# Grouping TensorE's steps in twos in a gated hybrid encoder layer on eight cores

## The edit

In the pairs, two own steps (tiles k and k+1, k even) are followed by two window steps; the side work of both stands ahead. In `c_g` and `x_c`, two own steps are followed by their two halo steps, and the slots of both tiles are given back only behind the halo steps. In `g_c`, `b_g` and `o0`, two own steps are followed by two `mix_h`, and in `v_a0` the four `mix_h` stand as two twos. The order of the loads, the ring, the other engines' programs and all arithmetic stay.

```diff
-    MIX_H_AT = {name: {k: [k] for k in range(KT)} for name in ("g_c", "b_g")}
-    MIX_H_AT["v_a0"] = {4 + 2 * j: [j] for j in range(BESIDE_V)}
-    MIX_H_AT["o0"] = {k: [BEFORE_O + k] for k in range(KT // 2)}
+    MIX_H_AT = {name: {k: [k - 1, k] for k in range(1, KT, 2)} for name in ("g_c", "b_g")}
+    MIX_H_AT["v_a0"] = {5 + 2 * j: [j, j + 1] for j in range(0, BESIDE_V, 2)}
+    MIX_H_AT["o0"] = {k: [BEFORE_O + k - 1, BEFORE_O + k] for k in range(1, KT // 2, 2)}
...
-            def halo_step(name, k, moving):
-
+            def halo_step(name, k):
+
+                moving = raw[:, slot_of("solo", name, k), :]
...
                     if name in WITH_HALO:
-                        done = halo_step(name, k, moving)
-                    if name not in HALF_LOADS or k % 2 == 1:
+                        if k % 2 == 1:
+                            halo_step(name, k - 1).then_inc(own_done, 1)
+                            halo_step(name, k).then_inc(own_done, 1)
+                    elif name not in HALF_LOADS or k % 2 == 1:
                         done.then_inc(own_done, 1)
...
-                for k in range(KT):
-                    pair_side(i, k)
-                    if i == 0 and k % 2 == 0:
-
-                        pe.wait_ge(*read_of("xT", k // 2))
-                    if k == 0 and i > 0:
+                for k2 in range(KT // 2):
+                    both = (2 * k2, 2 * k2 + 1)
+                    for k in both:
+                        pair_side(i, k)
+                    if i == 0:
+
+                        pe.wait_ge(*read_of("xT", k2))
+                    if k2 == 0 and i > 0:
                         pe.wait_ge(*own_acc_read(("q_b", "c_g", "q_a")[i - 1]))
-                    pe.wait_ge(*arrived("own", i, k))
-                    own_step(acc_own, own_T[:, k, :], raw[:, slot_of("own", i, k), :], k == 0, k == KT - 1) \
-                        .then_inc(own_done, 1)
-                    if k == 0 and i > 0:
+                    for k in both:
+                        pe.wait_ge(*arrived("own", i, k))
+                        own_step(acc_own, own_T[:, k, :], raw[:, slot_of("own", i, k), :], k == 0, k == KT - 1) \
+                            .then_inc(own_done, 1)
+                    if k2 == 0 and i > 0:
                         pe.wait_ge(win_read_act, i)
                         pe.wait_ge(win_read_dve, i)
                         if i == AFTER_PAIR + 1:
                             pe.wait_ge(halo_read, 1)
-                    pe.wait_ge(*split_done(i, k))
-                    window_step(i, k).then_inc(win_done, 1)
+                    for k in both:
+                        pe.wait_ge(*split_done(i, k))
+                        window_step(i, k).then_inc(win_done, 1)
```

## The program it belongs to

```python
h  = rms(x) * norm1_g
P  = h @ w_in                      # q,k,v of A; q,k,v of B; bg,cg,xc of C
A  = chunked attention, 16 heads of 128, own 64-token chunk + 8 before, rel. bias, QK-norm
B  = differential attention, 8 heads, block-causal by chunk, QK-norm, sub-norm per head
C  = bg * conv3(cg * xc)           # causal, depthwise
g_A, g_B, g_C = sigmoid(h @ w_gate + b_gate)
x  = x + (g_A*A + g_B*B + g_C*C) @ w_o
x  = x + relu(rms(x) @ w_mlp1)**2 @ w_mlp2
```

## Where the time went without the edit

| | |
|---|---|
| median of 3 runs | 1007.17 us (1007.06 to 1009.99) |
| the profiled execution | 1004.95 us |
| its span on the slowest core (0) | 1003.4 us |
| spans of the 8 cores | 997.3 to 1003.4 us |
| PE busy | 892.4 us, 89% of the span |
| ACT, DVE, POOL busy | 202.7, 160.2, 32.0 us |
| moved by DMA | 323.57 MB, mean 322 GB/s |
| chain that ended last | PE 69%, DMA 28%, ACT 1% |

### Its profile

The page is one execution under the profiler, slowest core; times in us unless marked ns, Lnnn a source line. Parts: engine busy times, 40 slices in busy tenths (PEclk is TensorE's granted clock), DMA queues, the critical chain, the costliest instruction groups (busy, mean ns, idle before and its releaser), DMA issues.

```text
span 1003.4 us, 11180 instructions; the slowest of 8 cores (997.3 to 1003.4 us)
## 1 busy us (share of the span) xinstructions
PE 892.4 (89%) x4332; PEld 409.1 (41%) x4332; DVE 160.2 (16%) x210; ACT 202.7 (20%) x448; POOL 32.0 (3%) x21
## 2 busy tenths in 40 slices
PE   3999999999999999899999999998877787666666
PEld 1555555323555555223446546655322222121121
DVE  2332322103322222203011302100100000000000
ACT  2242542321524522612120110100000000000000
POOL 0000100110000100100001200000000000000000
PEclk9999999999999999999999999999888888999999
DMA  8999999999999989989999999999999999999997
GB/s 255 344 346 333 341 297 337 342 335 312 309 321 330 318 287 311 302 256 314 314 295 324 336 346 341 305 299 336 338 351 334 341 345 347 336 344 346 335 342 252
DMA packets 46571, 323.57 MB, mean 322 GB/s; under 512 B 5036, under 2 KB 6188, under 8 KB 7736
## 3 DMA queue, kind: packets, MB, share of 16 engines
q1 hardware_dynamic: 46520, 322.86, 96.0%
HBM read 322.57 MB, written 0.26 MB: 322 GB/s over the span
## 4 chain that ended last, share of the span: by engine, by line
PE 69%; DMA 28%; ACT 1%; issue 1%; DVE 0%; SPq 0%; DVEq 0%; ACTq 0%
DMA raw<-weights_dram 28%; PE acc_own L364 21%; PE acc_win L364 8%; PE acc_win L388 7%; PE acc_win L389 6%; PE acc_win L390 6%; PE acc_win L500 4%; PE side L484 3%; PE acc_win L377 3%; PE side L485 2%; PE side L486 2%; PE side L401 2%; PE acc_own L500 1%; PE side L458 1%; PE side L511 1%; PE side L520 1%
## 5 line engine op out<-in xcount | busy, mean ns | idle before, releaser
L364 PE MATMUL acc_own<-raw,own_h 128*64 128x512 f32 x896 | 219.5, 611 | 7.0 <-DMA raw<-weights_dram 5.5
L364 PE MATMUL acc_win<-raw,kT 128*64 128x512 f32 x512 | 136.7, 658 | 51.6 <-DMA raw<-weights_dram 51.0
L973 DVE TENSOR_TENSOR w_lo<-raw,w_hi 128x1024 fp32r<-128x1024 f32 x64 | 78.2, 1225 | 223.9 <-ACT w_hi L712 223.9
L388 PE MATMUL acc_win<-w_hi,hT_hi 128*128 128x512 f32 x256 | 108.8, 425 | 2.9 <-DVE w_lo L973 2.9
L712 ACT ACTIVATE w_hi<-raw 128x1024 fp32r<-128x1024 f32 x64 | 67.2, 1054 | 195.1 <-PE acc_win L390 150.1
L364 PEld LDWEIGHTS acc_own<-raw,own_h 128*64 128x64 f32 x896 | 56.2, 138 | 114.1 <-issue 112.8
L389 PE MATMUL acc_win<-w_hi,hT_lo 128*128 128x512 f32 x256 | 102.1, 399 | 0.0
L390 PE MATMUL acc_win<-w_lo,hT_hi 128*128 128x512 f32 x256 | 101.1, 395 | 0.0
L364 PEld LDWEIGHTS acc_win<-raw,kT 128*64 128x64 f32 x512 | 38.4, 145 | 143.7 <-issue 143.6
L364 PE MATMUL acc_own<-raw,kT 128*64 128x512 f32 x256 | 68.3, 655 | 29.3 <-DMA raw<-weights_dram 29.2
L388 PEld LDWEIGHTS acc_win<-w_hi,hT_hi 128*128 128x128 f32 x256 | 48.5, 189 | 64.8 <-issue 55.7
(11 more groups left out here) (142 smaller groups left out, 521.9 us busy)
## 6 DMA issues: line engine op xcount, KB each, us to landing
raw<-weights_dram SPq DMA_DIRECT2D x303, 1024.0 KB, 13.4
x<-xw_dram SPq DMA_DIRECT2D x4, 512.0 KB, 9.1
wide<-rel_ext_dram SPq DMA_DIRECT2D x2, 512.0 KB, 16.0
raw<-weights_dram SPq DMA_DIRECT2D x2, 512.0 KB, 21.2
consts<-consts_dram SPq DMA_DIRECT2D x1, 512.0 KB, 24.1
out_dram<-kT SPq DMA_DIRECT2D x1, 256.0 KB, 2.0
first<-first_dram SPq DMA_DIRECT2D x1, 85.0 KB, 2.0
wide<-b_gate_dram SPq DMA_DIRECT2D x3, 8.0 KB
```

The source lines that it names most:

```text
L364: done = nc.tensor.matmul(acc[h * CHUNK:(h + 1) * CHUNK, c * N:(c + 1) * N], stationary, moving[:, (h * cols + c) * N:(h * cols + c + 1) * N],
L388: nc.tensor.matmul(o, hT_hi[:, k, tokens], w_hi[:, r, cols], start=(k == 0), stop=False)
L973: nc.vector.tensor_tensor(w_lo[:, n % SPLIT, :], raw[:, slot_of("keys", i, k // 2), (k % 2) * HALF:(k % 2 + 1) * HALF], w_hi[:, n % SPLIT, ...
```

## Timing with the edit

The edit saved 2.2% of the run time.

| | before | after |
|---|---|---|
| median | 1007.49 us (4 runs) | 985.38 us (4 runs, 984.60 to 986.97) |
| ratio | | 0.9776, 95% interval 0.9758 to 0.9794 |
| the profiled execution | 1004.95 us | 984.76 us |
| its span, slowest core | 1003.4 us (core 0) | 983.1 us (core 7) |
| spans of the cores | 997.3 to 1003.4 us | 977.5 to 983.1 us |

The time fell by 22.1 us, 20.2 between the profiled executions; forecast were 987 us and 20. A repeat gave 0.9779 (0.9763 to 0.9796).

What follows compares the result with a forecast made beforehand. TensorE was taken to bound the kernel up to `o1`, DMA the MLP. TensorE's 23.2 us less DMA's 3.2 gave 20: 1004.95 to 985, plus 2.2 for the median, 987 us; forecast 981 to 993, 8-in-10 range 979 to 998.

Steps and rivals of the forecast that it cites:

- What bounds the kernel: Whole kernel: TensorE sets the end up to `o1`, DMA in the MLP; TensorE's savings count only ahead of about 646 to 670 us.
- A change of kind costs 0.36, 0.34 and 0.28 us: Round trips between own steps and window, mixing and halo steps: 11.5 us in pairs, 6.8 in `g_c`, `b_g`, `o0`.
- Halo, 0.15 to 0.28: `c_g` and `x_c`: each halo round trip costs between these, taken as 0.28 us; savings of 1.9 and 1.6 us.
- `x_c`, 1.0 for halo step 4 in the wait: `x_c`, step 6: halo step 4 moves into TensorE's 2.75 us wait for ScalarE; gain 0 to 1.0, taken as 1.0 us.
- The start, cost 1.0: Pair 0: the first window step must wait for own step 1; cost 0 to 3.4 us, taken as 1.0.
- What DMA takes back, 0.9 to 4.8 us early and 0 to 2 later: Late own tiles at tile 11 of pair 1, most on core 7, then hiccups in pairs 2 and 3; taken as 3.2 us.
- All that is saved ahead of `o0` moves the tail forward, and slots cost 0: Ahead of the turning point, 646 to 670 us, TensorE's savings reach the end; halo slots returned 1.7 us later cost 0.
- Sum: All parts: 23.2 us of TensorE's time saved, all ahead of the turning point; DMA takes 3.2, net gain 20 us.
- DMA holds back pairs 0 and 1: Rival for the pairs: DMA capped at about 305 GB/s, their 11.5 us lost, about 995.5 us; chance 0.15 (993 to 1000).
- The edge at a step's end: Rival at step edges: the 0.36 us comes from the semaphore, so twos change nothing, 1007 us; chance 0.05 (no effect).
- The lower clock in TensorE's half: Rival: 8 tenths of the clock falls ahead of `o0`; 150 us of it lose 35 us, 1022 us; chance 0.05.
- 1% to spare for DMA in pairs 2 and 3: Pairs 2 and 3: 3 tiles per two steps, 3.11 us each, against 3.07 us per tile at about 342 GB/s.

Runs made afterwards that it cites:

- halo of 64 columns: Kernel before, steps singly, halo step given 64 stationary columns and half its work: own step 1.72 us, halo step 0.85 us; no total time given.
- air for DMA: Weight loads 8 to 47 (pairs 0 and 1) bring half their columns; on the changed kernel 980.66 us, ratio 0.9756, on the kernel before 1006.10 us.
- the repeat: The changed kernel run once more, unaltered, beside other runs: 983.34 us, ratio 0.9779 to the kernel before.
- the light kernel before: Kernel before with weight loads 8 to 47 (pairs 0 and 1) bringing only half their columns: 1006.10 us, ratio 0.9998.
- the parts alone: Kernel before with one part of the change each: only pairs in twos 996.85 us, only mixing steps 996.90 us, only halo steps 999.89 us.
- halo alone: Kernel before with only the halo steps of `c_g` and `x_c` in twos: 999.89 us, ratio 0.9945.
- pairs in twos: Kernel before with only the four pairs in twos: 1019.68 us on one chip with the low clock, 996.85 us, ratio 0.9898, on another.
- fours: Changed kernel with halo and mixing steps in fours: ratio 0.9807; changed kernel with only pair 2 in fours: 990.04 us in one execution.

## Review

### Why the prediction came out

- *What bounds the kernel*: shown. Added work in the MLP costs nothing, and TensorE's savings from `c_g` to `o0` reach the end but for the share below.
- *A change of kind costs 0.36, 0.34 and 0.28 us*: right in place, small in size. It is the width that costs (halo of 64 columns, and `v_b`), and two steps lost 0.45, 0.38 and 0.28. The 0.1 too little in the pairs is the spacing of 128-column matmuls, 0.231 then and 0.227 in longer runs, over 24 of them. Mixing brought 8.6 instead of 7.3 us, pairs 2 and 3 7.8 instead of 6.7.
- *Halo, 0.15 to 0.28*: 0.28 was right; `c_g` saved 2.0 against 1.9.
- *`x_c`, 1.0 for halo step 4 in the wait*: right, 56.5 to 53.9 is 2.6. That the shorter wait also spares most cores a stretch at 1.2 GHz (1.4 to 2.9 us) was missed.
- *The wait of 0.9 us in pair 2*: gone, right.
- *The start, cost 1.0*: with air for DMA pair 1 saved 3.3 us and pair 0 2.0, so the start cost 1.3: right within 0.3.
- *What DMA takes back, 0.9 to 4.8 us early and 0 to 2 later*: this step missed in size and place. Tile 11 was late on core 7 as named. But against the 5.3 us that were to be had DMA took 5.9 us from core 7 and 7.2 from core 3, and in the mean of the cores 3.8, partly because the wait halves the clock behind it (3.44 us for an own step on core 7), partly because the loads came no sooner; from core 0 it took next to nothing. Which core is hit varies: in the repeat core 3 is the first at `c_g`, at 178.9 us, and others are there at up to 185.7.
- *All that is saved ahead of `o0` moves the tail forward, and slots cost 0*: wrong in part. The loads of `o0` on core 7 (issued from 622 to 648 us) land after

```profile
DMA to landing us min/median/max: 9.3/10.4/11.4
```

  where they took 5.3 to 6.8 us on core 0 before and 5.6 to 7.1 on core 7. The stretches of `o0` on core 7, before and then after, end in granted clock, DMA's busy share and GB/s:

```profile
644.00:671.60 27.60, 27.60 (x112) 12.30 (x112) 2.25 (x3) 2.75 (x4) 0.00 (x0) 1.00 0.81 284
622.10:648.20 26.10, 26.06 (x112) 13.14 (x112) 2.25 (x3) 2.76 (x4) 0.00 (x0) 1.00 0.99 336
```

  On the eight cores the share was 0.81 to 0.88 and is 0.99 to 1.00: DMA no longer stands still there, and the turning point moved ahead of `o0`. The last stage in which it clearly pauses is now `x_c`. What the move cost is known only roughly. `up0` starts 24.0 us sooner in the mean of the cores and the MLP takes 3.9 us longer; but the MLP of the repeat is only 1.2 us longer than that of the light kernel before (291.8 against 290.6), and those of the two kernels without the change differ by 1.7 us, with the same loads and orders from `c_g` on. So it is 1 to 4 us. It isn't shown that the parts alone are free of it: their MLPs take 292.7, 291.6 and 290.9 us. What the later slots cost wasn't measured apart; with halo alone no wait for weights stands ahead of the MLP.
- *Sum*: on core 7 TensorE saved 24.1 us from `c_g` to `up0` (forecast 18.4), lost 0.6 before and 5.0 behind: 18.5, where the forecast for that core had 18.4 + 4.8 ahead of `c_g` less 4.8 at tile 11. In the mean of the cores it is 1.5 us before `c_g`, 22.5 from there to `up0` and 3.9 lost behind, 20.1. The net 20 came out because terms of TensorE's that were too small and a debit for DMA that was too small stood against each other; that it came so near is luck.
- *Rivals*: DMA holds back pairs 0 and 1 in part and not 2 and 3. The edge at a step's end fell with the halo of 64 columns. The lower clock in TensorE's half is real and costs 24 us where 160 us of it lie over pairs 2 and 3 (the prediction had 35 us for 150). Whether denser work makes it likelier stays open: on one chip it lay so with pairs in twos and with fours and never with the kernel before, on another not with pairs in twos.
- *1% to spare for DMA in pairs 2 and 3*: two steps with three tiles took 9.25 us, 3.08 per tile, where DMA brings one in 3.07 at the mean of about 342 GB/s of slices 29 to 39. It kept up, with nothing left over.
  "HBM Reference", section "Specifications (TRN2)", in the Trainium skill gives an effective 358 GB/s for each of two cores on one stack. By that figure an estimate has a tile in 2.93 us and 5% to spare in the same pairs; the slices, at 334 to 351, stay some 4.5% below it in the mean, and the measurement decides.

### What to carry to other kernels

Read what a switch between two shapes of stationary operand costs from the gap at its edges, and what a step takes without them from a place where it repeats; then group like steps as far as buffers and transfers allow; here twos paid and fours did not. Before counting such a gain, look at the time from issue to landing of the loads ahead of the spot: where it is several transfers long, a faster engine only meets the next tile sooner, and a grouped order asks for it sooner still. Expect the gains of several parts to add up only as far as DMA's own pauses reach; here they were nearly used up.

### What the runs showed of the hardware

- Going from 64 to 128 stationary columns and back costs 0.36 us, from 64 to 32 and back 0.28; 64 to 64 with another operand and accumulator nothing. From 64 to 128 the step ahead loses 0.15 us, with a change from float32 to fp32r or without.
- Matmuls of 128 by 512 columns settle from 0.231 to 0.227 us apart when 24 stand in a row instead of 12.
- Waits of 2.6 to 2.8 us of TensorE were followed, on some cores and not on others, by 3.4 or 6.8 us at 1.2 GHz. With the wait of 1.9 us in `x_c` it happened on no core of the kernel with the halo alone and on two of eight of the changed one (55.6 us instead of 53.9).
- The stretch of about 160 us at 0.81 came at most once on a core in a profiled execution. It began at 671 to 702 us or, in two executions, at 237 to 242 us, on all eight cores or on as few as two.
